# Latent attention: the modulation blocks of the loop over heads and query halves move behind the loop

**Profiler page.** One profiled execution on the slowest core, in us unless ns is written; L12 is line 12 of the kernel. 1 busy time (PEld: TensorE's weight loads), 2 busy tenths in 40 slices (PEclk: granted clock), 3 DMA queues, 4 the chain that ended last, 5 costly groups with the idle time before them and its releaser, 6 DMA issues.

```text
span 2098.3 us, 24040 instructions
## 1 busy us (share of the span) xinstructions
PE 2061.1 (98%) x9428; PEld 1665.1 (79%) x9428; DVE 1214.8 (58%) x2477; ACT 422.1 (20%) x805; POOL 598.5 (29%) x456
## 2 busy tenths in 40 slices
PE   7999999999999999999999999999999999999997
PEld 4776888688876887687788888588868868888865
DVE  6555577745766356746523667776676652345445
ACT  3334211022100111033130311031102323122101
POOL 0100366304653365300000066406650000003540
PEclk9999999999999999999999999999999999999998
DMA  9673476775768564843334466766574333434432
GB/s 379 252 271 121 191 289 268 275 252 222 298 233 303 202 249 176 300 161 110 151 125 157 161 243 268 277 235 241 227 276 175 140 156 121 161 141 180 151 136 75
DMA packets 61551, 437.85 MB, mean 209 GB/s; under 512 B 6976, under 2 KB 8768, under 8 KB 40448
## 3 DMA queue, kind: packets, MB, share of 16 engines
q1 hardware_dynamic: 28608, 317.82, 39.4%
q0 software_dynamic: 32256, 117.45, 15.9%
q10 hardware_dynamic: 576, 1.05, 0.1%
HBM read 434.20 MB, written 2.10 MB: 208 GB/s over the span
## 4 chain that ended last, share of the span: by engine, by line
PE 86%; DVE 8%; DMA 2%; POOL 2%; issue 1%; ACT 1%; SPq 1%; DVEq 0%; POOLq 0%; ACTq 0%
PE lin L1995 26%; PE small_ps L2141 17%; PE lin L2141 13%; PE small_ps L2206 5%; PE lin L2242 4%; PE lin L2206 4%; PE small_ps L1995 3%; PE lin L2476 3%; DMA ada_ring<-in_ada 2%; PE pstat L2118 1%; PE lin L2401 1%; DVE proj L1187 1%; DVE ada_ring L1140 1%; PE small_ps L2495 1%; DMA rec<-in_ada_pe 1%
## 5 line engine op out<-in xcount | busy, mean ns | idle before, releaser
L1995 PE MATMUL lin<-h,ring 128*128 128x256 f32 x1920 | 420.1, 380 | 4.4 <-ACT h L1034 2.4
L1995 PEld LDWEIGHTS lin<-h,ring 128*128 128x128 f32 x1920 | 362.5, 190 | 57.5 <-issue 8.2
L658 POOL TENSOR_TENSOR proj<-ring 128x1024 f32<-128x1024 f32 x51 | 120.3, 2358 | 854.0 <-PE lin L2141 689.3
L1140 DVE CUSTOM_DVE_ANT_0 ada_ring<-ada_ring,crow 128x1024 f32<-128x1024 f32 x224 | 265.7, 1220 | 36.9 <-DMA ada_ring<-in_ada 36.3
L643 POOL DMA_DIRECT2D ada_ring<-in_ada x224 | 121.8, 544 | 563.5 <-DVE sums L1140 528.3
L2141 PE MATMUL small_ps<-ring,h 128*128 128x256 f32 x864 | 195.5, 379 | 0.4
L2141 PEld LDWEIGHTS small_ps<-ring,h 128*128 128x128 f32 x864 | 163.9, 190 | 23.7 <-issue 1.6
L2141 PE MATMUL lin<-proj,sq 128*128 128x256 f32 x672 | 153.9, 379 | 0.0
L2141 PEld LDWEIGHTS lin<-proj,sq 128*128 128x128 f32 x672 | 127.7, 190 | 17.4
L1995 PE MATMUL lin<-rec,ring 128*128 128x258 f32 (+2 forms) x592 | 135.9, 380 | 0.0
L1995 PEld LDWEIGHTS lin<-rec,ring 128*128 128x128 f32 x592 | 112.2, 189 | 16.4
(11 more groups left out here) (465 smaller groups left out, 3003.4 us busy)
## 6 DMA issues: line engine op xcount, KB each, us to landing
ring<-in_w SPq DMA_DIRECT2D x66, 2048.0 KB, 8.5
ada_ring<-in_ada POOLq DMA_DIRECT2D x224, 512.0 KB, 6.1
ring<-in_w2a SPq DMA_DIRECT2D x30, 1536.0 KB, 7.9
ring<-in_gates SPq DMA_DIRECT2D x12, 2048.0 KB, 7.8
ring<-in_w2d SPq DMA_DIRECT2D x12, 1408.0 KB, 7.4
ring<-in_mproj SPq DMA_DIRECT2D x8, 2048.0 KB, 7.8
ring<-in_mtok SPq DMA_DIRECT2D x4, 2048.0 KB, 8.5
ring<-in_branch SPq DMA_DIRECT2D x4, 2048.0 KB, 7.6
```

Source lines behind the costliest of these rows:

```text
L658: W(combined_weights(j, 0), b12, b11, ALU.subtract).then_inc(s_weights_combined, 1)
L1140: V.tensor_tensor_reduce(w, w, crow[:, 0 if s < FIRST2 else 1], 1.0, 0.0, ALU.mult, ALU.add, sums[:, s % 3, b:b + 1]).then_inc(s_ada_used, 1)
L1995: ins = mm(dst, w[:, lo:lo + m], rhs(k), start=k == 0, stop=k == nk - 1)
```

**Old kernel.**

- three runs: 2102.57, 2104.29, 2104.38 us; median 2104.29
- the profiled execution: 2100.1 us, of which the span of the profile is 2098.3 us
- PE / PEld busy: 2061.1 us (98%) / 1665.1 us (79%)
- DVE / ACT / POOL busy: 1214.8 (58%) / 422.1 (20%) / 598.5 us (29%)
- granted TensorE clock, mean: 0.996
- chain that ended last: PE 86%, DVE 8%, others 6%
- L1140, all modulation blocks: 224 on DVE, 1220 ns each

**Computes.**

```python
def ada(cvec, w, b):
    return jnp.split(jax.nn.silu(cvec) @ w + b, 6, axis=-1)

# first_block, first layer
sh1, sc1, g1, sh2, sc2, g2 = [m[:, None, :] for m in ada(c, ada_w[i], ada_b[i])]
h_l = rmsnorm(x, norm1_g[i]) * (1 + sc1) + sh1
out_l, out_c = even_mixer(h_l, h_c, ...)          # latent attention + short convolution
x = x + g1 * out_l
x = x + g2 * swiglu(rmsnorm(x, norm2_g[i]) * (1 + sc2) + sh2, ...)

# inside even_mixer: 8 heads, 256 queries, 512 keys (latent and context tokens)
s = jnp.einsum('bqhd,bkhd->bhqk', q, k) * QK_SCALE
p = jax.nn.softmax(s, axis=-1)
a_l = jnp.einsum('bhqk,bkhd->bqhd', p, v)
s_l = b_gate * y                                  # gated short convolution
out_l = jnp.concatenate([a_l, s_l], axis=-1) @ w_o
```

**Modification.** In the loop, DVE reduced one modulation block at n = 5, 9 and 13. These three calls go. The number of blocks that the latent attention reduces stays 32, so `ada(ADA_IN_MLA - ada_blocks[0])` behind the loop now reduces 8 blocks where it reduced 5.

```diff
                     if n == 2:
                         dve.wait_ge(*taken(unit0[s, "in_c2"] + 1))
                         V.tensor_tensor(h[:, 4:8], proj[:, 0:4], y, ALU.mult).then_inc(s_conv_done, 1)
-                    if n > 4 and n % 4 == 1:
-                        ada(1)
                 ada(ADA_IN_MLA - ada_blocks[0])
```

**Outcome.** The kernel needs nearly the same time, 0.31% more.

| | median | lowest to highest | runs |
|---|---|---|---|
| before | 2103.75 us | 2098.96 to 2107.55 | 20 |
| after | 2109.61 us | 2105.00 to 2115.52 | 20 |

The ratio is 1.0031 with a 95% interval of 1.0024 to 1.0038: 6.5 us slower, between 5.0 and 8.0. The sum had been +6.9.

A forecast was written before the change was run, and what follows sets the result against it. PE, busy 98% of the span, was taken to bound the kernel. Loop 0, stall +5.2 and clock +1.7 gave +6.9 us, added to the median 2104.29: 2111.2 us, range 2108.0 to 2113.5.

The forecast's parts named there:

- The sum: Whole kernel: 0 for the loop, +5.2 for the stall, +1.7 for the clock, +6.9 us; ends +4.7 and +9.0.
- The loop at 0: Loop: removing three DVE blocks gains 0 us, as each fills a 1.39 us hole and pairs stay 4.36 us.
- The rival "faster": Loop: the blocks lengthen it, so removal saves 3.7 us while the tail stays inside PE's margin; 2100.6 us, chance 0.03.
- The stall of 5.2 us: Output projection: PE waits 5.2 us before its fourth unit for the first residual addition, delayed by the added blocks.
- the landing of the eighth block: Behind the loop: eighth block issued at 192.87, usable at 198.0, between 197.5 and 198.4.
- My lower end, 4.7 us: Output projection: smallest stall expected, 4.7 us, with the eighth block usable at 197.5.
- the landing of the group's first block: Behind the loop: the fourth block, issued at 184.69 when a slot came free, lands about 5.4 us later.
- 3.2 us for such a block: Block loads: the skill's estimate for 512 KB, giving a stall of 1.1 us and a time of 2105.4.
- The clock at 1.7 us: After the stall: PE's clock falls to 0.50 for one stay of 3.4 us, costing 1.7 us.
- The rival "the clock holds": After the stall: PE resumes at 1.00, so only +5.2 us, 2109.5; chance 0.13.
- Nothing repaid: After the stall: none of it comes back in PE's later waits; the repaid rival gave 2104.3, chance 0.07.

The follow-up runs named there:

- experiment 9: Changed kernel with the three blocks placed ahead of the loop, five left behind it; ratio 0.9995 to the kernel before, -1.1 us.
- experiment 5: Kernel before with two blocks in place of one at n = 5, 9 and 13, two left for the tail; ratio 1.0013, +2.7 us.
- experiment 1: Kernel before with only the block at n = 13 moved behind the loop, six blocks in the tail; ratio 1.0002.
- experiment 4: Changed kernel with three of the eight tail blocks and the next layer's gains put behind unit 2's residual addition; ratio 1.0004 to the kernel before.
- experiment 6: Changed kernel with blocks 27 to 29 loaded into a free part of another buffer, three more slots; ratio 1.0014 to the kernel before, +2.9 us.
- experiment 2: Kernel before with the blocks at n = 9 and 13 moved behind the loop, seven in the tail; ratio 1.0007, +1.5 us.
- experiment 8: The changed kernel run and profiled again, nothing altered; 2109.61 us, ratio 1.0031 to the kernel before.
- experiment 3: Changed kernel with ten unused products on PE ahead of its wait for the first addition; ratio 1.0022 to the kernel before, +4.6 us.

**Why the prediction was right.**

**The loop at 0: right, and shown.** Equal pace with the blocks gone (the trace after), without them and with nothing added elsewhere (experiment 9), and lost at once when a pass has two (experiment 5). The rival "faster" fell with that.

**The stall of 5.2 us: right in kind, 0.55 and 1.36 too large in the two profiles.** The chain was the one worked out: seventh and eighth blocks wait for a second round of use, issue and landing, the addition waits for them, PE for the addition. Experiments 1, 4 and 6 each cut one link of it (fewer blocks, another order, more slots) and each closes the gap. The mis-sized term is the landing of the eighth block. I took 5.05 us, the middle between 4.6 and 5.5; it was 4.70 in the first profile, so the first addition came 17.52 us after the tail's start and not 17.93, and the gap was 4.65. In the second profile it was 3.66, and the gap 3.84. My lower end, 4.7 us for a landing of 4.6, was thus too high: I had taken two landings of one execution for the bounds. Experiment 2 was missed by another term, the landing of the group's first block, which I had taken as 5.4 us, again from one execution, and which was 3.83 there. The early first block alone did not shorten the stall of the changed kernel (experiment 8).

The estimate from the Trainium skill's "DMA: Bandwidth & Descriptors", section "Anatomy of one DMA — SWDGE (gpsimd) path", 3.2 us for such a block, would have given a stall of 1.1 us. No landing in these traces was as short, the shortest of the 224 blocks being 3.6 us in each of them; the measured gaps decide against it.

**The clock at 1.7 us: right.** 1.53 us in one profile (19.06 - 17.53) and 1.7 in the other, one stay at 0.50 of some 3.4 us, behind PE's resumption. Experiment 3 shows the cause by taking the gap away and leaving the wait. The rival "the clock holds" predicted +5.2 in the times, and the interval of 5.0 to 8.0 does not exclude it; the windows do.

**Nothing repaid: right for the stretch.** The projection's 6.45 and 5.8 us in the two profiles and the 6.5 of the times agree; the sum of the steps was 6.9 against 6.2 measured (4.65 + 1.53). The 0.27 us between that and 6.45 were no term of mine: two rows at full clock take that much more than one, 10.63 + 17.53 - 27.89. So a stall forecast too large and a term left out partly cancel, and 6.9 beside 6.5 is closer than the steps are. For the layers behind, the times show it and the profiles do not, because of the later waits that come and go.

**The level.** I added the sum to a median of 2104.29; over 20 runs it is 2103.75. The profiled execution of before was a fast one, 2100.1 us: to set the whole span after against the whole span before would have made the change 12.4 us.

**What to carry to other kernels.**

Work may be taken out of a loop without gain and cost its full time elsewhere: see first whether it fills a hole of its own size, then who stands behind it in the queue at its new place. With a ring of slots that has run dry, what further blocks cost is one more round of use, issue and landing for each filling of the ring (here 6.2 us for three blocks: 1.53 from use to issue, 4.70 from issue to the next use), where their processing would be 3.7; a round differs from one execution to another by a microsecond or more. What decides is whether an engine with no slack waits for the last. On an engine that is busy through 98% of the span, price a hole as long as these (3.84 and 4.65 us) with its width and with the half clock behind it.

**What the runs showed of the hardware.**

Two things I had not expected. The first of three 512 KB blocks issued 1.1 us apart was usable after about 5.4 us in some executions (before, after, experiments 3 and 4) and after 3.7 to 3.8 in others (experiments 1, 2 and the second profile of the change). The changed kernel shows both, 5.40 and 3.72 us, with the same instructions; the cause is open.

And after one and the same gap of about 2 us the clock fell in some executions and not in others. The same wait on ACT, 1.93 us, stands at 684 us in the trace of before and at 693 in that of after. Behind it the rows of the kernel after, and then of the kernel before, read

```profile
694.00:698.00 4.00, 4.00 (x13) 3.26 (x13) 1.23 (x1) 2.66 (x6) 0.00 (x0) 0.60 0.97 414
```

```profile
686.00:690.00 4.00, 4.00 (x19) 3.11 (x19) 1.23 (x1) 1.20 (x3) 0.00 (x0) 1.00 0.67 283
```

0.60 against 1.00, for 13 against 19 matmuls in 4 us; before, the clock is at 1.00 from the wait's end at 683.90 on. Behind this wait it fell in seven of the eleven profiles. A wait of 2.43 us at the start did the same: the 16 matmuls behind it took 5.07 us after and 3.69 before, which is the shift of 1.32 us that the trace after carries from there. Gaps of 0.90 (experiment 2) and of 1.06 in the loop left the clock alone; those of 3.84 and 4.65 did not. At the start the fall cost 1.38 us in this profile and 2.93 in that of experiment 8 (the same 16 matmuls took 6.62 us there), so such falls may be a part of the scatter of some 4 us around the median; that was not tested.
